# Four 32-row DMAs in place of one 128-row DMA for each 1 MiB unit of a weight stream

## The chip, the cores and the metric

The kernel runs on the 8 cores of one Trainium2 chip as one program. The metric is the device time of the slowest core in microseconds (us), for one launch. Every core holds 128 of the 1024 tokens, and a halo of 64 tokens that lie before them. There is no traffic between cores: each reads the whole set of weights for itself.

## The reference

One layer of an encoder block over x of 1024 tokens by 1024 features, in float32: a SwiGLU feed-forward, a mixer (windowed attention with sinks, and a short causal convolution, gated and merged), and a second SwiGLU. Each is scaled, shifted and gated by nine vectors that a linear map makes of silu(c), and each ends in a layer norm.

```python
mod = (silu(c) @ w_cond + b_cond).reshape(b, 9, d)      # sh1, sc1, g1, sh2, ...
h = x * (1 + sc1) + sh1
x = layer_norm(ALPHA * x + 0.5 * g1 * swiglu(h, ffn1_w1, ffn1_w3, ffn1_w2), ln1_g, ln1_b)
h = x * (1 + sc2) + sh2
x = layer_norm(ALPHA * x + g2 * hybrid_mixer(h, ...), ln2_g, ln2_b)
h = x * (1 + sc3) + sh3
x = layer_norm(ALPHA * x + 0.5 * g3 * swiglu(h, ffn2_w1, ffn2_w3, ffn2_w2), ln3_g, ln3_b)
```

## The kernel before

All weights are laid out by the host as one `stream` of 127 units. A unit is 128 rows (one per SBUF partition) of 2048 float32, so 8 KB a row and 1 MiB in all, contiguous in HBM. 91 units are weights and 36 are slices of `w_cond`; `STREAM` gives their order and `PLACE` the place of a unit in it.

SyncE (SP) loads the stream in that order. The buffer `raw` has `RAW_SLOTS = 9` slots of a unit each. `load_unit(s)` first waits, from the tenth unit on, until the unit that was in its slot has been used up (`unit_mm` counts weight units that TensorE has finished, `cond_done` the two products of a `w_cond` unit on VectorE). Then it starts one DMA of [128, 2048], which adds 16 to the semaphore `raw_in` of the slot when it has landed (L393). Between units, SP also issues the few other loads: `table` and `c_row` at the start, `x_t` behind unit 0, `pos` and `x_main` behind unit 16, `x_halo` behind unit 26. `x_halo` fills `xh`, 64 rows of 4 KB; `x_main` fills `xm`, 128 rows of 4 KB. All are on SP's one queue. The two stores of `out` come at the end.

Who uses a unit:

- A weight that is "split" (78 of the 91) is rounded by ScalarE to float32r into `w_hi` (`highs`, L768), then VectorE writes the rest, raw minus high, into `w_lo`, which lies over the same bytes as `raw` (`low`, L1042). TensorE then multiplies with both (`unit_tile` through `products` and `halo_products`, L420 to L427).
- A "plain" weight is multiplied by TensorE directly from `raw` (`plain_tile`, L439; `last_down_plain`, L529).
- A `w_cond` unit is multiplied by silu(c) and summed on VectorE (`cond_unit`, L1028).

Each of them waits once for the whole unit, with `wait_ge(raw_in[slot], 16 * (s // RAW_SLOTS + 1))`. The order of work on every engine is written out by hand, so a late unit holds its engine and what stands behind it.

Of the kernel before, what the change touches and what calls it, by code (L numbers as in the profile page):

```python
# [24 lines left out]
P = 128  # L25
# [28 lines left out]
UNIT = 2048  # L54
NB = 512
RAW_SLOTS = 9
WARM_UP = 3
SPLIT_SLOTS = 4
AHEAD = 2
# [56 lines left out]
def cond_blocks(c):  # L116

    if c < KD:
        return [(1, c), (0, c)]
    v, m = divmod(c - KD, KD // 2)  # L120
    return [(2 + v, 2 * m), (2 + v, 2 * m + 1)]
# [31 lines left out]
PLACE = {u: s for s, u in enumerate(STREAM)}  # L153
# [46 lines left out]
def encoder_block(nc, stream, c_row, x_t, x_main, x_halo, table, pos, out):  # L200
    with ExitStack() as ctx:
        def sem(name):
            return ctx.enter_context(nc.semaphore(name))
# [4 lines left out]
        def place(name, shape, dt=F32, offset=None):  # L208
            size = 4 * int(np.prod(shape[1:]))
            size += (-size) % 32  # L210
            if offset is None:
                offset = at[0]
                at[0] += size
            t = nc.alloc_sbuf_tensor_at(name, shape, dt, offset=offset)
            return t, offset + size

        raw, _ = place("raw", [P, RAW_SLOTS, UNIT])
        w_hi, _ = place("w_hi", [P, SPLIT_SLOTS, UNIT], F32R)

        w_lo, _ = place("w_lo", [P, RAW_SLOTS, UNIT], F32R, nc.sbuf_base + (-nc.sbuf_base) % 32)  # L220

# [94 lines left out]
        def hi_tile(w):  # L316

            i = SPLIT_NO[w]
            if SPLIT_SLOTS <= i < N_START:
                return hi_start[:, i - SPLIT_SLOTS, :]  # L320
            return w_hi[:, i % SPLIT_SLOTS, :]
# [6 lines left out]

        raw_in = [sem(f"raw_in{i}") for i in range(RAW_SLOTS)]
        tab_in, c_in = sem("tab_in"), sem("c_in")  # L330
# [52 lines left out]
        @block.sync  # L383
        def _(sp):
            def load_unit(s):

                if s >= RAW_SLOTS:
                    kind, n = STREAM[s - RAW_SLOTS]
                    if kind == "weight":
                        sp.wait_ge(unit_mm, n + 1)  # L390
                    else:
                        sp.wait_ge(cond_done, 2 * n + 2)
                sp.dma_start(raw[:, s % RAW_SLOTS, :], stream[s]).then_inc(raw_in[s % RAW_SLOTS], 16)  # L393

            sp.dma_start(tab[:, :], table).then_inc(tab_in, 16)
            sp.dma_start(silu_c[:, :], c_row.to_broadcast([P, D])).then_inc(c_in, 16)
            for s in range(len(STREAM)):
                load_unit(s)
                if s == 0:
                    sp.dma_start(h_full[:, :, :], x_t).then_inc(xt_in, 16)  # L400
                if s == len(START):
                    sp.dma_start(pos_i[:, :], pos).then_inc(pos_in, 16)
                    sp.dma_start(xm[:, :], x_main).then_inc(xm_in, 16)
                if s == len(START) + RAW_SLOTS + 1:

                    sp.wait_ge(unit_mm, N_START)
                    sp.dma_start(xh[:, :], x_halo).then_inc(xh_in, 16)

            for n in range(2):
                cols = slice(n * NB, (n + 1) * NB)  # L410
                sp.wait_ge(y_ready, n + 1)
                sp.dma_start(out[:, cols], xm[:, cols]).then_inc(stored, 16)
            sp.wait_ge(stored, 32)
# [3 lines left out]
        def _(pe):  # L417
# [15 lines left out]
            def plain_tile(w, kk, bank, k):  # L433

                s = PLACE[("weight", w)]
                slot = s % RAW_SLOTS
                if kk == 0:
                    pe.wait_ge(raw_in[slot], 16 * (s // RAW_SLOTS + 1))
                mm = pe.matmul(ps[:, bank, :], h_full[:, k, 0:P],  # L439
                               raw[:, slot, kk * NB:(kk + 1) * NB], start=(k == 0),  # L440
                               stop=(k == KD - 1))
                if kk == UNIT // NB - 1:
                    mm.then_inc(unit_mm, 1)
# [23 lines left out]
            def project_plain(units, bank, ready=None):  # L467

                depth = UNIT // NB
                for i, w in enumerate(units):  # L470
                    for kk in range(depth):
                        if ready is not None:
                            ready(i * depth + kk)
                        plain_tile(w, kk, bank, i * depth + kk)

            def project_own(units, bank):

                for i, w in enumerate(units):
                    for kk in range(UNIT // NB):
                        if w in PLAIN:  # L480
                            plain_tile(w, kk, bank, i * (UNIT // NB) + kk)
                        else:
                            unit_tile(units, i, kk, bank, NB, h_a, h_b, None)
# [37 lines left out]
            def last_down_plain():  # L521

                w = N_WEIGHTS - 1
                s = PLACE[("weight", w)]
                pe.wait_ge(g_ready, 2 * N_CHUNKS)
                pe.wait_ge(raw_in[s % RAW_SLOTS], 16 * (s // RAW_SLOTS + 1))
                for n in range(2):
                    for t in range(2):
                        mm = pe.matmul(ps[:, Y + n, :], g_t[:, t, :],  # L529
                                       raw[:, s % RAW_SLOTS, t * D + n * NB:t * D + (n + 1) * NB],  # L530
                                       start=False, stop=(t == 1))
                    mm.then_inc(y_half, 1)
# [12 lines left out]
            def ffn(f, ready):  # L545
# [7 lines left out]
                for k, j, part in FIRST_TILES[f]:  # L553
                    i, kk = divmod(k, UNIT // NB)
                    units, bank = ((gate[j], GATE_BANK[f][j]), (up[j], UP_BANK[f][j]))[part]
                    ready(k)
                    if units[i] in PLAIN:
                        plain_tile(units[i], kk, bank, k)
                    else:
                        unit_tile(units, i, kk, bank, NB, h_a, h_b, halo(bank))  # L560
# [37 lines left out]
                if f == 1:  # L598
                    last_down_plain()
                else:  # L600
                    down_unit(f, last, 0, halo=False)
                    down_unit(f, last - 1, 0, own=False)
                    down_unit(f, last - 1, 1, own=False)
                    down_unit(f, last, 0, own=False)
# [21 lines left out]

            pe.wait_ge(silu_c_done, 1)
            pe.wait_ge(rows_read, 4)
            pe.wait_ge(raw_in[PLACE[("weight", 0)]], 16)
            for _ in range(WARM_UP):  # L630
                pe.matmul(ps[:, UP_BANK[0][1], :], eye, silu_c[:, 0:NB], start=True, stop=True)
            pe.wait_ge(rows_read, N_ROWS)
# [122 lines left out]
        def _(act):  # L755
            split = 0

            def highs(upto):

                nonlocal split  # L760
                while split < len(SPLIT) and SPLIT[split] < upto:
                    s = PLACE[("weight", SPLIT[split])]
                    act.wait_ge(raw_in[s % RAW_SLOTS], 16 * (s // RAW_SLOTS + 1))
                    if split >= N_START:

                        before = split - (SPLIT_SLOTS if split >= N_START + SPLIT_SLOTS else N_START)
                        act.wait_ge(unit_mm, SPLIT[before] + 1)
                    act.activation(hi_tile(SPLIT[split]), raw[:, s % RAW_SLOTS, :], ACT.Copy)\  # L768
                        .then_inc(hi_done, 1)
                    split += 1  # L770
# [46 lines left out]
            def ffn(f):  # L817
                gate, up, down = FFN[f]
                first = TOGETHER[f]

                highs(gate[first][f] + 1)
                for j in range(first):
                    silu_gate(f, j)
                    if f == 0:
                        silu_halo(j)
                    highs(gate[first][-1] + 1 + f * AHEAD)
                for j in range(first):
                    read_g(f, j)
                    highs(gate[first][-1] + 1 + AHEAD)
# [177 lines left out]
        def _(dve):  # L1007
# [13 lines left out]
            def cond_unit(c):  # L1021

                s = PLACE[("cond", c)]
                slot = s % RAW_SLOTS
                dve.wait_ge(raw_in[slot], 16 * (s // RAW_SLOTS + 1))
                for n, (v, k) in enumerate(cond_blocks(c)):
                    row = raw[:, slot, n * D:(n + 1) * D]
                    dve.scalar_tensor_tensor(out=row, in0=row, scalar=1.0, in1=silu_c[:, :],  # L1028
                                             op0=ALU.mult, op1=ALU.mult,
                                             accum_out=mod[:, v, k:k + 1]).then_inc(cond_done, 1)  # L1030
# [508 lines left out]
```

## Time and profile before

| | |
|---|---|
| median of 3 runs | 433.58 us (431.01 to 433.78) |
| span of the profiled execution, slowest core (core 6) | 434.5 us |
| spans of the eight cores | 428.3 to 434.5 us |
| TensorE busy | 379.9 us, 87% |
| VectorE busy | 347.6 us, 80% |
| ScalarE busy | 223.0 us, 51% |
| bytes moved by DMA | 136.23 MB, mean 314 GB/s over the span |
| SP's queue, share of 16 DMA engines' span | 93.7% |

The profile is one execution. Its span, from the first to the last instruction of core 6, is 0.9 us above the median of the runs. A share of DMA is the time that packets took, over 16 engines and the span. In a short window a share can pass 100%, since a packet counts with its whole duration in the window where it starts.

### The profile page before, as it was taken

The page shows a single profiled execution, that of the slowest core. Times are in us where ns is not written, and L with a number is a line of the kernel's source. Part 1 is how long each engine was busy: PE and PEld are TensorE (multiplying, and loading weights), DVE is VectorE, ACT ScalarE, POOL GpSimd, SP SyncE. Part 2 cuts the span into 40 slices and gives each one's busy share as a digit, 9 for nine tenths or more (in the row PEclk, how much of TensorE's full clock was granted, in tenths as well). Part 3 has the DMA queues.
Part 4 walks back from the last instruction along what each step waited for, and adds up shares of the span by engine and source line. Part 5 has one row for each costly group of instructions (what it writes and reads, how often), then busy time and mean ns, then how long its engine had stood idle before and what let it go on. Part 6 is the DMA issues. An engine that isn't in the chain of part 4 may idle for free.

```text
span 434.5 us, 4379 instructions; the slowest of 8 cores (428.3 to 434.5 us)
## 1 busy us (share of the span) xinstructions
PE 379.9 (87%) x1670; PEld 284.9 (66%) x1670; DVE 347.6 (80%) x435; ACT 223.0 (51%) x242; POOL 0.2 (0%) x4
## 2 busy tenths in 40 slices
PE   5279699989996999999999999778599998969992
PEld 5147478768785788887477744566457786747770
DVE  0588776798789799896799689789769987868766
ACT  3444446652435355461555264667086756466640
POOL 0000000000000000000000000000000000000000
PEclk9799889999997999999999999899979999999997
DMA  8999998999999999999999999999999999999901
GB/s 194 328 340 332 339 307 294 310 344 324 324 348 338 333 344 336 342 325 296 330 342 298 330 336 341 343 342 344 333 345 300 321 341 343 343 340 330 354 38 48
DMA packets 19397, 136.23 MB, mean 314 GB/s; under 512 B 2288, under 2 KB 2416, under 8 KB 3120
## 3 DMA queue, kind: packets, MB, share of 16 engines
q1 hardware_dynamic: 19376, 135.96, 93.7%
q8 instruction: 13, 0.21, 0.2%
q14 instruction: 8, 0.07, 0.1%
HBM read 135.42 MB, written 0.52 MB: 313 GB/s over the span
## 4 chain that ended last, share of the span: by engine, by line
PE 48%; DMA 24%; DVE 19%; ACT 6%; issue 2%; SPq 1%; DVEq 0%; ACTq 0%
DMA raw<-stream 24%; PE ps L420 11%; PE ps L421 10%; PE ps L422 10%; DVE w_lo L1042 8%; PE ps L427 5%; PE ps L426 5%; DVE raw L1028 5%; PE ps L439 4%; ACT w_hi L768 3%; PE ps L492 1%; PE ps L537 1%; ACT h_full L912 1%; DVE pre L1213 0%; DVE stats L1216 0%
## 5 line engine op out<-in xcount | busy, mean ns | idle before, releaser
L1042 DVE TENSOR_TENSOR w_lo<-raw,w_hi 128x2048 fp32r<-128x2048 f32 x74 | 168.4, 2288 | 33.2 <-ACT w_hi L768 33.0
L768 ACT ACTIVATE w_hi<-raw 128x2048 fp32r<-128x2048 f32 x74 | 140.6, 1916 | 75.0 <-DMA raw<-stream 74.8
L1028 DVE SCALAR_TENSOR_TENSOR raw<-raw,silu_c 128x1024 f32<-128x1024 f32 x72 | 84.9, 1217 | 10.6 <-DMA raw<-stream 10.6
L420 PE MATMUL ps<-w_hi,h_a 128*128 128x512 f32 (+1 forms) x200 | 77.2, 386 | 7.8 <-DVE w_lo L1042 4.8
L422 PE MATMUL ps<-w_lo,h_a 128*128 128x512 f32 (+1 forms) x216 | 81.1, 375 | 0.0
L421 PE MATMUL ps<-w_hi,h_b 128*128 128x512 f32 (+1 forms) x200 | 74.3, 371 | 0.0
L420 PEld LDWEIGHTS ps<-w_hi,h_a 128*128 128x128 f32 x200 | 38.1, 190 | 20.2 <-DVE w_lo L1042 5.6
L422 PEld LDWEIGHTS ps<-w_lo,h_a 128*128 128x128 f32 x216 | 41.4, 192 | 7.5
L420 PE MATMUL ps<-w_hi,g_a 128*128 128x512 f32 x84 | 35.2, 419 | 11.5 <-DVE w_lo L1042 11.0
L427 PE MATMUL ps<-w_lo,h_a 128*128 128x512 f32 (+1 forms) x120 | 45.1, 376 | 0.0
L439 PE MATMUL ps<-raw,h_full 128*128 128x512 f32 x96 | 44.3, 616 | 0.7 <-ACT h_full L867 0.7
L421 PEld LDWEIGHTS ps<-w_hi,h_b 128*128 128x128 f32 x200 | 38.1, 191 | 5.8 <-issue 0.2
L426 PE MATMUL ps<-w_hi,h_a 128*128 128x512 f32 (+1 forms) x104 | 38.0, 365 | 0.0
L421 PE MATMUL ps<-w_hi,g_b 128*128 128x512 f32 x84 | 33.9, 403 | 0.0
L422 PE MATMUL ps<-w_lo,g_a 128*128 128x512 f32 x84 | 33.7, 402 | 0.0
L439 PEld LDWEIGHTS ps<-raw,h_full 128*128 128x128 f32 x96 | 18.5, 197 | 22.5 <-issue 19.4
L420 PEld LDWEIGHTS ps<-w_hi,g_a 128*128 128x128 f32 x84 | 16.1, 192 | 19.2 <-issue 15.1
L427 PEld LDWEIGHTS ps<-w_lo,h_a 128*128 128x128 f32 x120 | 22.9, 191 | 4.0
L426 PEld LDWEIGHTS ps<-w_hi,h_a 128*128 128x128 f32 x104 | 19.6, 189 | 3.2
L422 PEld LDWEIGHTS ps<-w_lo,g_a 128*128 128x128 f32 x84 | 16.2, 193 | 4.0
L884 ACT ACTIVATE h_full<-h_full,coef 128x192 f32<-128x192 f32 x8 | 4.4, 548 | 27.9 <-DVE coef L1035 27.9
L421 PEld LDWEIGHTS ps<-w_hi,g_b 128*128 128x128 f32 x84 | 16.2, 193 | 3.2
(199 smaller groups left out, 405.1 us busy)
## 6 DMA issues: line engine op xcount, KB each, us to landing
raw<-stream SPq DMA_DIRECT2D x127, 1024.0 KB, 16.8
h_full<-x_t SPq DMA_DIRECT2D x1, 768.0 KB, 11.6
silu_c<-c_row SPq DMA_DIRECT2D x1, 512.0 KB, 6.9
xm<-x_main SPq DMA_DIRECT2D x1, 512.0 KB, 18.7
out<-xm SPq DMA_DIRECT2D x2, 256.0 KB, 2.1
xh<-x_halo SPq DMA_DIRECT2D x1, 256.0 KB, 18.5
tab<-table SPq DMA_DIRECT2D x1, 151.5 KB, 2.7
pos_i<-pos SPq DMA_DIRECT2D x1, 1.0 KB, 16.9
```

The source lines that it names most:

```text
L420: pe.matmul(dst, a, hi, start=first, stop=False)
L421: pe.matmul(dst, b, hi, start=False, stop=False)
L422: return pe.matmul(dst, a, lo, start=False, stop=last)
L426: pe.matmul(dst, a, hi, start=first, stop=False)
L427: return pe.matmul(dst, a, lo, start=False, stop=last)
L439: mm = pe.matmul(ps[:, bank, :], h_full[:, k, 0:P], raw[:, slot, kk * NB:(kk + 1) * NB], start=(k == 0), stop=(k == KD - 1))
L492: mm = pe.transpose(ps[:, TURN_BANK[f][j], cols], g[:, cols], eye)
L537: mm = pe.transpose(ps[:, bank + k // 4, (k % 4) * P:(k % 4 + 1) * P], col[:, k:k + 1].broadcast_to([P, P]), eye)
L768: act.activation(hi_tile(SPLIT[split]), raw[:, s % RAW_SLOTS, :], ACT.Copy)\
L884: act.activation(h_full[:, k, :], h_full[:, k, :], ACT.Identity, bias=coef0[:, 0, k:k + 1], scale=coef0[:, 1, k:k + 1])\
L1028: dve.scalar_tensor_tensor(out=row, in0=row, scalar=1.0, in1=silu_c[:, :], op0=ALU.mult, op1=ALU.mult, accum_out=mod[:, v, k:k + 1]).then_ ...
L1042: dve.tensor_tensor(w_lo[:, slot, :], raw[:, slot, :], hi_tile(w).bitcast(F32), ALU.subtract)\
```

## The change

`load_unit` starts four DMAs of [32, 2048] where it started one of [128, 2048]. All four add 16 to the same semaphore, so a whole unit is now 64, and every wait for a unit asks for 64 times the round. Nothing else is changed: the order of the stream, the nine slots, the wait ahead of a slot's reuse, and all work on the other engines.

```diff
 RAW_SLOTS = 9
+BAND_ROWS = 32
+UNIT_IN = 16 * P // BAND_ROWS
...
-                sp.dma_start(raw[:, s % RAW_SLOTS, :], stream[s]).then_inc(raw_in[s % RAW_SLOTS], 16)
+                for first in range(0, P, BAND_ROWS):
+                    rows = slice(first, first + BAND_ROWS)
+                    sp.dma_start(raw[rows, s % RAW_SLOTS, :], stream[s, rows, :])\
+                        .then_inc(raw_in[s % RAW_SLOTS], 16)
...
-                    pe.wait_ge(raw_in[slot], 16 * (s // RAW_SLOTS + 1))
+                    pe.wait_ge(raw_in[slot], UNIT_IN * (s // RAW_SLOTS + 1))
...
-            pe.wait_ge(raw_in[PLACE[("weight", 0)]], 16)
+            pe.wait_ge(raw_in[PLACE[("weight", 0)]], UNIT_IN)
...
-                    act.wait_ge(raw_in[s % RAW_SLOTS], 16 * (s // RAW_SLOTS + 1))
+                    act.wait_ge(raw_in[s % RAW_SLOTS], UNIT_IN * (s // RAW_SLOTS + 1))
...
-                dve.wait_ge(raw_in[slot], 16 * (s // RAW_SLOTS + 1))
+                dve.wait_ge(raw_in[slot], UNIT_IN * (s // RAW_SLOTS + 1))
```

## Rows read from the trace of the kernel before

**Rows 1.** Spans of the cores: us, mean granted TensorE clock.

```profile
core 2: 428.3 us, clock 0.960
...
core 6: 434.5 us, clock 0.959
```

**Rows 2.** The page: DMA share and GB/s in 40 slices, and the packets.

```profile
DMA  8999998999999999999999999999999999999901
GB/s 194 328 340 332 339 307 294 310 344 324 324 348 338 333 344 336 342 325 296 330 342 298 330 336 341 343 342 344 333 345 300 321 341 343 343 340 330 354 38 48
DMA packets 19397, 136.23 MB, mean 314 GB/s; under 512 B 2288, under 2 KB 2416, under 8 KB 3120
```

**Rows 3.** Stretches: us; PE, PEld, DVE, ACT, POOL busy; PEclk, DMA share, GB/s.

```profile
120.00:160.00 40.00, 36.19 (x152) 29.19 (x151) 34.49 (x51) 16.60 (x17) 0.00 (x0) 0.91 1.00 343
...
360.00:400.00 40.00, 33.64 (x144) 25.39 (x143) 31.56 (x20) 24.73 (x16) 0.00 (x0) 1.00 1.00 340
...
412.00:434.50 22.50, 13.79 (x71) 10.17 (x69) 15.35 (x21) 6.49 (x8) 0.00 (x0) 0.90 0.14 56
```

**Rows 4.** Waits: who waited for whom, us in total, times, longest.

```profile
ACT w_hi L768 <- DMA raw<-stream: 74.8, 42, 7.2
DVE w_lo L1042 <- ACT w_hi L768: 33.0, 36, 2.5
...
DVE raw L1028 <- DMA raw<-stream: 10.6, 2, 8.1
```

**Rows 5.** SP's own waits, the same columns.

```profile
SPq L393 <- PE ps L427: 181.3, 37, 19.5
SPq L393 <- PE ps L422: 97.7, 32, 6.1
```

**Rows 6.** The chain that ended last, by engine, share of the span.

```profile
PE 48%; DMA 24%; DVE 19%; ACT 6%; issue 2%; SPq 1%; DVEq 0%; ACTq 0%
```

**Rows 7.** DMA issues: engine, count, KB each, us from issue to landing.

```profile
raw<-stream SPq DMA_DIRECT2D x127, 1024.0 KB, 16.8
...
xm<-x_main SPq DMA_DIRECT2D x1, 512.0 KB, 18.7
...
xh<-x_halo SPq DMA_DIRECT2D x1, 256.0 KB, 18.5
```

**Rows 8.** Line L393: ns of an issue, minimum, median, maximum; first and last start.

```profile
L393 SPq DMA_DIRECT2D raw<-stream x127: 327/328/1193, 1.6 to 396.7; - x127
```

**Rows 9.** SP in time: start, us, what.

```profile
1.65 0.42 SPq L393 DMA_DIRECT2D raw<-stream  x1
2.11 0.43 SPq L400 DMA_DIRECT2D h_full<-x_t  x1
2.59 6.01 SPq L393 DMA_DIRECT2D raw<-stream  x8
```

**Rows 10.** DMA view, core 6, 2 to 414 us: packets and bytes; SP's queue, share.

```profile
DMA packets 19067, 135.58 MB, mean 329 GB/s; under 512 B 2250, under 2 KB 2354, under 8 KB 2802
...
q1 hardware_dynamic: 19046, 135.30, 98.4%
```

**Rows 11.** The same, core 6, 102 to 105 us: 128-row units alone.

```profile
DMA packets 166, 1.20 MB, mean 401 GB/s; under 512 B 20, under 2 KB 20, under 8 KB 20
```

**Rows 12.** The same, core 6, 62.5 to 66.1 us: the packets of xm.

```profile
DMA packets 350, 1.05 MB, mean 293 GB/s; under 512 B 158, under 2 KB 158, under 8 KB 285
...
q1 hardware_dynamic: 350, 1.05, 91.3%
```

**Rows 13.** The same, core 6, 97.3 to 100.3 us: the packets of xh.

```profile
DMA packets 157, 0.77 MB, mean 257 GB/s; under 512 B 31, under 2 KB 31, under 8 KB 95
...
q1 hardware_dynamic: 157, 0.77, 107.2%
```

**Rows 14.** The same, core 2, 95.2 to 98.2 us: the packets of xh.

```profile
DMA packets 155, 0.76 MB, mean 254 GB/s; under 512 B 30, under 2 KB 30, under 8 KB 94
```

More of the change, by code:

```diff
@@ L525, in last_down_plain @@
                 pe.wait_ge(g_ready, 2 * N_CHUNKS)
-                pe.wait_ge(raw_in[s % RAW_SLOTS], 16 * (s // RAW_SLOTS + 1))
+                pe.wait_ge(raw_in[s % RAW_SLOTS], UNIT_IN * (s // RAW_SLOTS + 1))
                 for n in range(2):
```

## The prediction

> **What bounds the kernel now.** I read the views in this order: cores, slices of the page, stretches, waits, chain, and then the DMA view in short windows.
>
> The cores lie within 6.2 us of each other at one clock [rows 1], so one core tells the story. In the slices the DMA engines are busy 90% or more almost from the first slice to the 38th, at about 340 GB/s where nothing disturbs them, and then nearly nothing is left to move [rows 2]. So the stream of weights ends near 414 us, and the last 20 us are arithmetic without loads: the stretch from 412 us on has a DMA share of 0.14 [rows 3]. Taken from 2 to 414 us, 135.58 MB pass at 329 GB/s and the queue's packets fill 98.4% of the 16 engines' time [rows 10]. There is next to no slack in that stretch: time that a packet gains in length has nowhere to hide.
>
> TensorE and VectorE are not far behind. In the two stretches shown they are busy 33.6 to 36.2 and 31.6 to 34.5 of 40 us [rows 3]. The waits say which of the two sides is late: ScalarE waits 74.8 us for units to land, and VectorE 10.6 us for its own [rows 4]. SP on the other hand waits long for slots (181.3 and 97.7 us) [rows 5], while a unit takes 16.8 us from issue to landing [rows 7] against 412/127 = 3.24 us between units. So about five units stand in the queue at any time: SP's waits are for the far end of a long queue and don't starve the engines. The chain of waits gives TensorE 48% and DMA 24% of the span [rows 6]; it follows whichever was later at each step, and with the DMA engines full the two are balanced. Slower arithmetic would cost something here, slower loads cost nearly their full amount.
>
> **The change part by part.**
>
> *SP issues 508 DMAs in place of 127.* One issue takes 328 ns at the median and 1193 ns at most [rows 8]; when the first nine units go out with nothing to wait for, eight take 6.01 us, 0.75 us each [rows 9]. Four cost 1.3 to 3.0 us a unit, under the 3.24 us between units. The last band of a unit starts three issues later, 1.0 to 2.3 us, and the queue of 16.8 us hides that. Without that cover, which is only at the very start, it would cost three issues of 0.46 us (2.11 less 1.65) [rows 9], 1.4 us. There the engines have other bytes to move. I take 0; the bounds are 0 and 1.4 us.
>
> *More end-of-DMA packets.* The page counts 2288 packets under 512 B. There are 135 DMAs, and 135 x 16 + 128 rows of `pos` is exactly 2288 [rows 2], so each DMA has one small packet on each of 16 engines. 381 more DMAs mean 381 more on every engine. The nearest price: in the window with xm and `pos`, 350 packets, 158 of them small, took 0.913 x 16 x 3.6 = 52.6 us of engine time for 1.05 MB [rows 12]. At the stream's mean, 0.984 x 16 x 412 / 135.30 = 47.9 us per MB [rows 10], that is 50.3 us. The excess of 2.3 us over 158 is at most 15 ns each, and 381 of them 5.7 us. The lower bound is 0, if they fall into stalls. I take 3 us.
>
> *The waits* of TensorE, ScalarE and VectorE ask for 64 in place of 16. They are as many as before and stand in the same places: 0. None is for a part of a unit, so a band that lands early helps nobody.
>
> *The rows of a DMA.* This is the term that decides. The bytes and the 8 KB packets are the same, but each DMA covers 32 partitions instead of 128, with two rows for each of 16 engines. The trace has no such load. It has one that covers 64: `xh`. The stretch in which its packets move is slow on core 6, 257 GB/s at a share of 107.2% [rows 13], and so on core 2, 254 GB/s [rows 14]. The engines are not idle there, their packets are longer. A smaller packet is no explanation: xm has the same 4 KB rows, but 128 of them, and moves at 293 GB/s with the engines only 91.3% busy and 127 more small packets among them [rows 12 and 13]. Two microseconds after xh, with 128-row units alone, the same engines reach 401 GB/s [rows 11]. So a byte takes 401/257 = 1.56 times as long beside the 64-row load as at the engines' best: as if half of the packets took twice as long.
>
> The Trainium skill, "SBUF — State Buffer", section "Door 1: The DMA port swizzle", speaks against this change. By it 16 ports lead into the SBUF, partitions 0 to 31 reach only 8 of them, and 0 to 63 the same 8; it states 189 GB/s for 1 MiB on 32 partitions, against 328 on 128. The slow stretch of the 64-row load agrees in direction [rows 13]. By its 189 GB/s the stream would take 135.58/0.189 = 717 us and the kernel about 740 us; the sum below goes by the rows instead.
>
> How slow all-banded units are has two bounds. None of the packets meets another: 329 GB/s as now [rows 10]. Every packet takes twice its shortest time: 401/2 = 200 GB/s. The nearest row is 257, and half of the packets doubled gives 401/1.5 = 267. Four bands of a unit are in flight one behind the other, and each engine drifts through them at its own pace, so some engines are on other bands than their neighbours: half is the value without preference. I take 260 GB/s, between 254 and 267.
>
> *The sum.* At 260 GB/s the 135.58 MB take 521.5 us instead of 412: +109.5 us. With 3 us of small packets the span becomes 434.5 + 109.5 + 3 = 547.0 us. The profiled span is 0.9 us above the median, so the forecast is 546 us. The tail of 20 us stays. All arithmetic is then faster than the loads: a unit comes every 521.5/127 = 4.1 us, and what is late next is again ScalarE behind the landing.
>
> **The rivals.**
>
> *Lockstep.* The 16 engines stay together, all on the same band, and every packet doubles. 135.58/0.200 = 677 us, so 434.5 + 265 = 700 us; with 227 GB/s, halfway from 254, it is 597 us and 620. For it: all four bands enter the queue back to back, with equal work for every engine. Against it: stalls differ between engines, and the 64-row load's stretch showed 1.56 and not 2. Its place is 620 to 700 us. The same page's section "Can I just issue two DMAs to hit both halves?" says that two such loads at once brought only 6% over one; no run here shows that.
>
> *No change, the other side.* Rows could be given to engines so that no two meet, or the slow stretch of xh could be a chance of that moment. Then only small packets are added: 434 to 440 us. For it: the work of each engine stays equal. Against it: the slow stretch on two cores [rows 13, 14]. It decides if the rate stays above 325 GB/s (135.58/0.325 = 417 us, 5 us more than now).
>
> *SP becomes the bound.* If each issue takes the longest one seen, 1193 ns, four are 4.8 us a unit, 127 units 606 us and the kernel about 629. For it: bursts of issues ran at 0.75 us. Against it: the median of 328 ns, and a quarter of the rows in each.
>
> *Faster.* If shorter DMAs kept the engines nearer to their best, 401 GB/s, the loads would take 338 us and TensorE with its 380 us of work would set the end, near 415 us. Nothing in the rows speaks for it.
>
> **How the numbers follow.** Forecast 0.69, lockstep 0.13, no change 0.11, SP 0.04, faster 0.03. The forecast's own range is 485 us (the rate of the xm stretch, 293 GB/s: 463 us, 51 more) to 620 us. The whole range is 437 to 650: it takes in the upper half of "no change" and the lower part of lockstep, and leaves out faster (0.03), half of "no change" (0.055) and the longer lockstep (0.08), 0.165 together. About 1% is what a measurement of this kernel can tell from no change. Faster by more than that has 0.03, within it 0.11, slower 0.86.
>
> **What would show it.** In the changed kernel the page should show the DMA share at 9 in all slices of a longer stream, but some 260 GB/s in them; 2288 + 6096 small packets; ScalarE's wait for units grown from 74.8 us by most of the 110; SP's waits for slots shorter than the added time explains, with issues still near 0.33 us. SP-bound would show gaps in the DMA share and back-to-back issues on SP. Lockstep would show 200 to 227 GB/s at a full share. The forecast is wrong in its main step if GB/s stays near 340 in the undisturbed slices. A TensorE that idles more could also run at a lower granted clock (0.91 in a stretch with waits [rows 3]); it would add only where its work outlasts 4.1 us a unit.

## The result, and the profile after

The changed kernel takes 603.41 us at the median against 433.68 us of the kernel before on the same chip, a ratio of 1.392 (95% interval 1.383 to 1.400). Ratios, here and below, leave out executions in which the cores of one die ran longer at a lower granted clock. The profiled execution spans 597.3 us on its slowest core, 162.8 us more than the 434.5 us before [rows 1].

The cores no longer lie together (spans and clocks):

```profile
core 0: 541.9 us, clock 0.905
core 1: 539.0 us, clock 0.900
...
core 7: 597.3 us, clock 0.876
```

The page of the slowest core: DMA share and GB/s in 40 slices, packets, and the chain that ended last by engine.

```profile
DMA  8999999999999999999999999999999999999970
GB/s 203 227 224 228 226 232 228 230 226 228 233 230 231 227 231 234 235 230 229 231 238 237 238 237 234 234 234 237 235 235 238 237 238 245 255 254 256 256 191 35
DMA packets 25496, 136.28 MB, mean 228 GB/s; under 512 B 8384, under 2 KB 8512, under 8 KB 9216
...
DMA 61%; PE 18%; SPq 8%; DVE 6%; ACT 3%; issue 3%; DVEq 0%; ACTq 0%
```

The DMA engines are as full as before [rows 2], but where 340 GB/s passed there are now 224 to 238, and 256 at the end. The small packets are 2288 + 6096 = 8384, to the packet. DMA has grown from 24% of the chain [rows 6] to 61%.

The same core in stretches (us; PE, PEld, DVE, ACT, POOL busy; PEclk, DMA share, GB/s), the last one around the end of the stream:

```profile
100.00:200.00 100.00, 75.58 (x290) 58.49 (x291) 62.20 (x81) 34.73 (x31) 0.00 (x0) 0.88 1.02 229
...
500.00:575.00 75.00, 52.99 (x223) 40.42 (x222) 43.45 (x28) 34.60 (x22) 0.00 (x0) 0.91 1.02 254
575.00:597.30 22.30, 12.21 (x56) 8.31 (x55) 14.69 (x19) 5.65 (x8) 0.00 (x0) 0.89 0.22 66
```

The last stretch still holds the end of the stream, as its counterpart before did [rows 3]. By the packets' records in the two traces the last unit has landed at 580.7 us, and at 415.8 us before. The tail behind it is 16.6 us where it was 18.7. So the whole loss lies in the stream. Over 2 to 575 us the DMA view has:

```profile
DMA packets 24998, 134.78 MB, mean 235 GB/s; under 512 B 8284, under 2 KB 8385, under 8 KB 8833
...
q1 hardware_dynamic: 24975, 134.49, 101.9%
```

That is 235 GB/s against 329 [rows 10], at a full share both times (above 100% over so long a stretch, the records of an engine's packets overlap a little). The waits say who pays:

```profile
ACT w_hi L773 <- DMA raw<-stream: 243.4, 69, 9.7
```

ScalarE's wait for landings has grown by 168.6 us [rows 4], which is the loss and a little more. TensorE idles between units, and the mean granted clock of the slowest core has gone from 0.959 [rows 1] to 0.876. It is busy for 425.4 us in place of 379.9 and still waits.

A core that ends early, core 1, shows what the slowest core hides. Its slices:

```profile
GB/s 198 223 232 230 234 233 221 232 234 233 232 235 235 237 239 236 240 243 242 250 247 251 255 254 249 269 282 306 317 320 309 317 329 312 288 319 328 335 131 39
```

and two of its stretches, columns as above:

```profile
100.00:200.00 100.00, 78.64 (x304) 60.88 (x302) 64.36 (x81) 36.08 (x34) 0.00 (x0) 0.88 1.02 235
...
400.00:500.00 100.00, 85.64 (x334) 62.89 (x333) 78.12 (x73) 53.39 (x42) 0.00 (x0) 0.93 1.02 315
```

All cores begin alike, at 211 to 234 GB/s in the second to sixth slices. Some rise to 300 and more later, with the same kind of DMA, and some hardly do. Which ones do differs between executions: in two others of this kernel, core 7 ended at 544.2 and 554.6 us, and core 5 (600.6) and core 6 (602.6) were the last. The metric takes the slowest core, here the one that rises least.

### The profile page after: what moved, and what is told of

Its sections match the earlier page's. It is cut to its first block, busy times and chain, and to the rows that moved or that the text cites. A ratio compares the mean times of both kernels' runs of the same rounds, so it can differ in the third digit from the quotient of the medians.

```text
span 597.3 us, 4760 instructions; the slowest of 8 cores (539.0 to 597.3 us)
## 1 busy us (share of the span) xinstructions
PE 425.4 (71%) x1670; PEld 310.6 (52%) x1670; DVE 351.9 (59%) x435; ACT 224.9 (38%) x242; POOL 0.2 (0%) x4
## 2 busy tenths in 40 slices
DMA packets 25496, 136.28 MB, mean 228 GB/s; under 512 B 8384, under 2 KB 8512, under 8 KB 9216
## 4 chain that ended last, share of the span: by engine, by line
DMA 61%; PE 18%; SPq 8%; DVE 6%; ACT 3%; issue 3%; DVEq 0%; ACTq 0%
DMA raw<-stream 61%; SPq L397 8%; PE ps L425 4%; PE ps L426 3%; PE ps L427 3%; DVE w_lo L1047 3%; ACT w_hi L773 3%; PE ps L444 2%; PE ps L432 2%; PE ps L431 2%; DVE raw L1033 1%; PE ps L534 0%; DVE pre L1437 0%; DVE pre L1218 0%; DVE stats L1221 0%
## 5 line engine op out<-in xcount | busy, mean ns | idle before, releaser
L425 PE MATMUL ps<-w_hi,h_a 128*128 128x512 f32 (+1 forms) x200 | 84.7, 424 | 64.3 <-DVE w_lo L1047 47.4
L427 PE MATMUL ps<-w_lo,h_a 128*128 128x512 f32 (+1 forms) x216 | 86.1, 399 | 0.0
L425 PEld LDWEIGHTS ps<-w_hi,h_a 128*128 128x128 f32 x200 | 41.4, 207 | 83.9 <-DVE w_lo L1047 35.0
L426 PE MATMUL ps<-w_hi,h_b 128*128 128x512 f32 (+1 forms) x200 | 79.6, 398 | 0.0
L425 PE MATMUL ps<-w_hi,g_a 128*128 128x512 f32 x84 | 39.0, 464 | 33.7 <-DVE w_lo L1047 30.2
L444 PE MATMUL ps<-raw,h_full 128*128 128x512 f32 x96 | 50.2, 678 | 14.0 <-DMA raw<-stream 13.2
L427 PEld LDWEIGHTS ps<-w_lo,h_a 128*128 128x128 f32 x216 | 45.1, 209 | 8.8
L432 PE MATMUL ps<-w_lo,h_a 128*128 128x512 f32 (+1 forms) x120 | 48.5, 404 | 0.0
L426 PEld LDWEIGHTS ps<-w_hi,h_b 128*128 128x128 f32 x200 | 41.9, 210 | 6.1 <-issue 0.2
L431 PE MATMUL ps<-w_hi,h_a 128*128 128x512 f32 (+1 forms) x104 | 41.5, 399 | 0.0
L426 PE MATMUL ps<-w_hi,g_b 128*128 128x512 f32 x84 | 37.5, 447 | 0.0
L427 PE MATMUL ps<-w_lo,g_a 128*128 128x512 f32 x84 | 37.0, 440 | 0.0
L432 PEld LDWEIGHTS ps<-w_lo,h_a 128*128 128x128 f32 x120 | 25.6, 214 | 4.9
L431 PEld LDWEIGHTS ps<-w_hi,h_a 128*128 128x128 f32 x104 | 22.2, 214 | 4.1
```

The source lines that it names most:

```text
L425: pe.matmul(dst, a, hi, start=first, stop=False)
L426: pe.matmul(dst, b, hi, start=False, stop=False)
L427: return pe.matmul(dst, a, lo, start=False, stop=last)
L431: pe.matmul(dst, a, hi, start=first, stop=False)
L432: return pe.matmul(dst, a, lo, start=False, stop=last)
L444: mm = pe.matmul(ps[:, bank, :], h_full[:, k, 0:P], raw[:, slot, kk * NB:(kk + 1) * NB], start=(k == 0), stop=(k == KD - 1))
```

## The experiments

Two theories stood against each other. Theory A, that of the forecast: it matters which partitions one DMA covers, because its 16 engines get in each other's way on a narrow part of the SBUF. Theory B: it matters how many DMAs there are (issues on SP, completions, small packets).

**The same number of DMAs, spread over all partitions.** The whole difference to the changed kernel:

```diff
-                for first in range(0, P, BAND_ROWS):
-                    rows = slice(first, first + BAND_ROWS)
+                for first in range(P // BAND_ROWS):
+                    rows = slice(first, P, P // BAND_ROWS)
```

> Four DMAs a unit, of 32 rows each as in the changed kernel, but every fourth partition (0, 4, 8, ... then 1, 5, 9, ...), so that each DMA is spread over the whole SBUF. Same number of DMAs, same 8 KB packets, same rows per engine. Theory A: faster than the changed kernel, 434 to 520 us; the upper part if two engines still meet on one part. Theory B, or if only the count of rows in a DMA matters: about 600 us.

It takes 444.96 us against 444.06 of the kernel before on the chip of this run, a ratio of 1.004 (1.0005 to 1.0078). Its page, GB/s and packets:

```profile
GB/s 215 333 338 332 343 319 239 315 323 330 334 344 337 323 346 329 322 340 234 325 333 267 320 343 334 345 338 329 323 334 271 320 336 346 348 337 327 319 67 47
DMA packets 25496, 136.28 MB, mean 308 GB/s; under 512 B 8384, under 2 KB 8512, under 8 KB 9216
```

ScalarE's wait for units:

```profile
ACT w_hi L773 <- DMA raw<-stream: 47.5, 27, 6.1
```

SP's issue line (ns: minimum, median, maximum):

```profile
L397 SPq DMA_DIRECT2D raw<-stream x508: 468/579/1492, 1.6 to 406.2; - x170
```

The packets are the same in number and size as in the changed kernel, to the last one, there are 508 issues again, and each is slower than there. The rate is that of the kernel before. Theory B has fallen: its whole price, issues and small packets together, is 0.9 us at the medians, at most 0.8%.

**The same number, all partitions, a quarter of the columns.**

```diff
-                    rows = slice(first, first + BAND_ROWS)
-                    sp.dma_start(raw[rows, s % RAW_SLOTS, :], stream[s, rows, :])
+                    cols = slice(first, first + NB)
+                    sp.dma_start(raw[:, s % RAW_SLOTS, cols], stream[s, :, cols])
```

> Four DMAs a unit as in the changed kernel, but each covers all 128 partitions and a quarter of the columns (2 KB a row). Theory A (a DMA of few adjacent partitions makes the 16 engines get in each other's way): the loss of 170 us is gone, 434 to 460 us, at most some 3% for shorter packets, and about 320 GB/s from the first slices on. Theory B (the number of DMAs costs: 508 issues on SP, 381 more small packets on each engine): about 600 us, as the changed kernel.

474.15 us against the same 444.06, ratio 1.068 (1.062 to 1.074), above the 434 to 460 expected. The rate no longer begins at 220, as theory A has it, but this shape has a price of its own that I had put at 3%. Its data packets are of 2 KB, four for each one of 8 KB (74264 packets in all, nearly all under 8 KB), the 2 KB pieces lie 8 KB apart in HBM, and the slices seldom reach 340:

```profile
GB/s 212 260 292 285 321 300 220 273 326 300 315 278 341 316 275 340 292 286 329 295 297 301 307 343 303 314 331 288 330 311 229 304 309 325 328 316 328 337 39 44
DMA packets 74264, 136.28 MB, mean 288 GB/s; under 512 B 8384, under 2 KB 8512, under 8 KB 74240
```

**Two DMAs of 64 adjacent rows.** Only `BAND_ROWS = 64` differs from the changed kernel.

> Two DMAs a unit, of rows 0 to 63 and 64 to 127. Theory A, in the form in which 64 adjacent partitions are no wider a way than 32 (the packets beside the 64-row load of the kernel before were slow): as the changed kernel, 560 to 620 us, 220 to 235 GB/s at the start. Theory A in a form in which the width grows with the partitions: half the loss, near 500 us. Theory B (the number of DMAs): 127 more DMAs in place of 381, a third of the loss, near 490 us.

587.9 us in the profiled execution; the other three times are 600.5 to 612.2, where the kernel before takes 444.06. No ratio was formed. Half as many DMAs and twice the partitions bring neither the 500 us of a width that grows nor theory B's 490:

```profile
GB/s 211 224 223 223 225 222 235 228 229 227 228 228 228 226 226 228 227 229 231 229 232 233 236 237 237 239 250 253 258 265 260 265 267 264 273 272 269 274 152 36
```

So the price hardly falls with the width of a band: 64 adjacent partitions are about as narrow as 32 (side by side in the next run). That answers to `xh`, whose 64 rows made the slow stretch [rows 13].

**The shapes side by side, loads alone.** SP loads 18 units in each of seven shapes through the nine slots, `for load in (whole, rows32, rows64, cols512, step4, rows16, step2)`.

> All arithmetic is left out: only the stream is loaded, 18 units in each of seven shapes, one after the other, each stage waiting for its last landing. In order: one DMA of 128 rows; four of 32 adjacent rows; two of 64 adjacent rows; four of 128 rows by 512 columns; four of 32 rows at step 4; eight of 16 adjacent rows; two of 64 rows at step 2. Theory A: about 340 or more, 210 to 230, 210 to 230, 320 or more, 300 or more, 100 to 120 and 300 or more GB/s. Theory B: 340, then falling with the number of DMAs: two 310, four 230 whatever their shape, eight 150.

Stretches of core 1 within the seven stages, in that order (us; POOL busy; PEclk; DMA share; GB/s):

```profile
8.00:62.00 54.00, 0.00 (x0) 1.00 1.00 338
66.00:151.00 85.00, 0.00 (x0) 1.00 1.02 220
156.00:240.00 84.00, 0.00 (x0) 1.00 1.02 222
245.00:307.00 62.00, 0.00 (x0) 1.00 0.97 302
312.00:366.00 54.00, 0.00 (x0) 1.00 0.99 335
371.00:514.00 143.00, 0.00 (x0) 1.00 1.03 129
519.00:574.00 55.00, 0.00 (x0) 1.00 0.99 338
```

Every spread shape with 8 KB rows runs at 335 to 338, like whole units. 32 and 64 adjacent rows run at 220 and 222, 16 adjacent rows at 129. The columns lose a tenth here. Theory A tells right in all seven stages which are slow; its numbers missed by a little in three (338 for 340 or more, 302 for 320 or more, 129 for 100 to 120). Eight DMAs a unit at theory B's 150 is near the 129, but four at step 4 refute it.

The trace holds the duration of every packet, and these show what the rates average over. On core 1, an 8 KB packet takes 309 ns at the median in the stage of whole units, and also at steps 4 and 2. With 32 adjacent rows the median is 605 ns, nine tenths lie between 547 and 648 ns, and 10 of 2284 are under 350 ns. With 64 rows the median is 614 ns, with 16 rows 1005 ns. So it isn't that half of a band's packets are slow: nearly every one takes about twice the 309 ns. The rate falls to 65% and not to half, because some packets of whole units are slow too: their mean is 385 ns, that of the 32-row bands 599. In the changed kernel, core 7 from 100 to 200 us, the median is 582 ns, and no 8 KB packet is under 450 ns.

The Trainium skill, "SBUF — State Buffer", section "Door 1: The DMA port swizzle", has 32 and 64 partitions alike on 8 of 16 ports, at 189 and 196 GB/s for transfers of 1 MiB and with the same limit of about 218 GB/s for longer ones. The trace agrees that they are alike: in a full queue they reach 220 and 222 GB/s.

**HBM side or SBUF side?** Adjacent partitions were so far also adjacent rows in HBM. Here the two are set apart: `dma_start(raw[to[i], slot, :], stream[s, of[i], :])`, with `to` and `of` each either adjacent or spread.

> All arithmetic is left out, as in the two runs of loads before it: 18 units in each of seven stages. A band of 32 adjacent partitions is also a band of 32 adjacent rows of the unit in HBM, so the runs so far don't say on which side its price arises. Here the two sides are told apart (the data lands in other rows than the kernel's). In order: adjacent rows to adjacent partitions, 32 (known: 218 to 222 GB/s); every fourth row of HBM to 32 adjacent partitions; 32 adjacent rows to every fourth partition; every eighth row to 16 adjacent partitions; 16 adjacent rows to every eighth partition; bands of 32 adjacent on two queues at once, SP with partitions 0 to 63 and ACT with 64 to 127; the same with every fourth row and partition. Theory A, SBUF side: 220, 220, 320 or more, 130, 250 or more, 300 or more, 320 or more. Theory A, HBM side: 220, 320 or more, 220, 250 or more, 130, 220 or a little more, 320 or more.

Core 2, the seven stages in the order of the expectation, the same columns:

```profile
8.00:88.00 80.00, 0.00 (x0) 1.00 1.02 222
94.00:176.00 82.00, 0.00 (x0) 1.00 1.02 222
182.00:239.00 57.00, 0.00 (x0) 1.00 0.98 319
244.00:382.00 138.00, 0.00 (x0) 1.00 1.02 135
387.00:477.00 90.00, 0.00 (x0) 1.00 0.72 204
482.00:559.00 77.00, 0.00 (x0) 1.00 1.02 238
564.00:618.00 54.00, 0.00 (x0) 1.00 0.97 326
```

Spreading the source changes nothing (222 and 222); spreading the destination brings 319. It is the SBUF side. The fifth stage missed its 250. Its share is only 0.72, so the engines idle: an issue takes 589 ns at the median in that stage and one starts every 0.63 us (112 from 399.6 to 470.0 us), so eight a unit take 5.1 us, as long as 1.05 MB at 204 GB/s. There SP is the bound. The sixth stage missed as well: two queues, one for each half of the partitions, have 238 GB/s here and 234 to 278 on the other cores, where 300 or more was expected.

**Order of the bands.** `for first in (0, 64, 32, 96)` in place of `range(0, P, BAND_ROWS)`.

> The changed kernel with the four bands of a unit issued in the order 0, 64, 32, 96 in place of 0, 32, 64, 96. Number, size and rows of the DMAs are the same. Theory A with step: still in step at the start, 200 to 230 GB/s, but a drift of two packets, not four, takes two engines apart, so the rise to 300 comes sooner: 500 to 570 us. Theory A without step, and the theory that the number of DMAs costs: 590 to 610 us, as the changed kernel.

572.05 us against 440.24 of the kernel before on the chip of this run, ratio 1.296 (1.290 to 1.302). Slowest core, core 4:

```profile
GB/s 195 235 238 238 238 238 237 240 247 240 249 248 249 243 247 255 257 248 248 251 259 256 249 249 249 252 251 253 249 244 245 245 248 250 252 248 244 246 171 37
```

It begins at 235 to 240 instead of 225 and never passes 259. The other order helps by some 7% against the changed kernel's ratio of 1.392; the two ran on different chips, but in the next run, side by side, it is 232 against 218 GB/s. The time is a little above the 500 to 570 expected. The early rise that should have brought it is absent on this core, but not on all: in the same execution core 7 ended at 474.6 us. A stretch of core 7 (columns as for the changed kernel):

```profile
120.00:237.00 117.00, 112.54 (x522) 87.09 (x521) 99.45 (x137) 57.00 (x66) 0.00 (x0) 0.99 1.02 341
```

For 117 us its bands of 32 adjacent rows pass at 341 GB/s, the rate of whole units, and its 8 KB packets take 385 ns at the median. So a band of 32 partitions isn't slow in itself: the same DMAs are slow or not, by something else that differs between cores and executions.

**Are the engines in step?** The first try at giving 8 of the 16 engines a lead:

```diff
+                for i in range(times):
+                    r = slice(8 * i, 8 * i + rows)
+                    sp.dma_start(pad[r, :], stream[0, r, :]).then_inc(pad_in, 16)
                 for _ in range(18):
```

> All arithmetic is left out, as in the run of loads before it: 18 units in each of seven stages. What is asked is whether the bands are slow because the 16 engines go through them in step. Some stages begin with a few loads of 8 rows of 8 KB, which, if a load of 8 rows is spread over 8 engines, give those engines a head of one packet each, so that the others run ahead. In order: four bands of 32 in ascending order (218 to 222 GB/s seen before); the same behind four loads of 8 rows (half of a unit's packets as lead); the same behind four loads of 4 rows; bands in the order 0, 64, 32, 96; that order behind two loads of 8 rows; two bands of 64 behind four loads of 8 rows; whole units. Theory A with step (engines that are on the same 64 partitions at the same time share the way, and a lead of half a unit ends that): 220, 320 or more, about 260, 220, 320 or more, 320 or more, 340 GB/s, provided that the engines that share a part are not among the same 8. Theory A without step (a band of 32 partitions is slow in itself): about 220 in the first six stages.

Core 4, stages two to five (32 rows behind four loads of 8 rows, behind four of 4 rows; the order 0, 64, 32, 96 without and with a lead):

```profile
98.00:182.00 84.00, 0.00 (x0) 1.00 1.01 216
192.00:276.00 84.00, 0.00 (x0) 1.00 1.01 217
280.00:358.00 78.00, 0.00 (x0) 1.00 1.02 232
366.00:440.00 74.00, 0.00 (x0) 1.00 1.02 232
```

The first stage, without a lead, has 218. No lead changed anything. The next run used more and other leads, before halves of 64 rows:

> All arithmetic is left out, as in the runs of loads before it: 18 units in each of seven stages, every unit as two bands of 64 adjacent partitions. Ahead of the stages stand 0, 1, 2, 3, 6, 8 and 12 loads of 8 rows (one in 16 partitions), which the run with leads showed as 8 packets each, so one packet on each of 8 engines. A band gives each engine 4 packets, so the two groups of 8 engines should come to lie on different halves at some of these leads and on the same half at others. Theory with step: 218 to 222 GB/s without a lead, and at least one of the six leads above 300 GB/s, others between. Theory without step, or if the engines fall back into step, or if the engines that share a part are both in the same group of 8: 216 to 235 GB/s in all seven.

Core 1, all seven stages between the dips:

```profile
GB/s 166 217 220 218 217 151 225 223 222 220 222 151 223 224 224 224 159 218 219 217 221 219 144 222 222 222 222 204 153 218 217 217 220 162 168 219 218 222 217 183
```

Nothing again, but both runs have a fault that this one made plain: twelve leads took SP 7.43 us to issue, 0.62 us each, into an empty queue, and a packet is done in about that time. The lead was gone before the bands came. So a third run puts the leads behind 8 units that are still in the queue:

> As the run with leads before it, which put the leads into an empty queue, where one issue took 0.62 us and the packets were gone before the bands came. Here they are issued behind the first 8 of the 18 units of a stage, with 8 units still in the queue, so that 8 engines really fall behind. Every unit is two bands of 64 adjacent partitions; all arithmetic is left out. Leads in order: none; 1, 2, 4, 6 and 8 loads of 8 rows; 4 loads of 4 rows. A band is 4 packets on each engine. Theory with step: 220 GB/s throughout in the first stage and in the first half of each; behind the lead of 4 packets above 300 GB/s, behind 2 and 6 about 260, behind 1 about 235, behind 8 (a whole unit) 220 again, behind 4 loads of 4 rows about 260. Theory without step, or if the engines fall back: 216 to 235 GB/s in all.

Core 3, stages without a lead, and behind 2, 4 and 8 loads of 8 rows (second halves of the stages, the lead included):

```profile
10.00:95.00 85.00, 0.00 (x0) 1.00 1.00 214
...
215.00:275.00 60.00, 0.00 (x0) 1.00 1.01 216
310.00:366.00 56.00, 0.00 (x0) 1.00 1.02 210
...
505.00:555.00 50.00, 0.00 (x0) 1.00 1.02 203
```

The leads bring nothing. "In step" has not been shown. It would fit two facts: nearly all packets of a band are slow together, and core 7 above escaped for a while. The leads don't refute it either: if the engines that share a part are both among the same 8, no such load can part them, and no run here could choose engines one by one.

**Does the rate rise by itself?** 126 units in bands of 32, one after the other, `for _ in range(126)`.

> All arithmetic is left out, as in the runs of loads before it: 126 units, each as four bands of 32 adjacent partitions, in one go and without a stop. In the changed kernel the cores begin at 205 to 235 GB/s and some rise to 290 to 335 later. If that rise comes from the stream alone (engines drifting apart in a full queue), it shows here too: 220 GB/s at first and over 250 on some cores in the last third, 480 to 570 us. If it needs what the arithmetic does to the stream (late slots, short queues, other loads between units), the rate stays at 216 to 225 GB/s to the end and the time is near 132.1 MB / 0.22 = 600 us.

Core 2, the slowest, in thirds:

```profile
10.00:200.00 190.00, 0.00 (x0) 1.00 1.02 218
200.00:400.00 200.00, 0.00 (x0) 1.00 1.02 218
400.00:600.00 200.00, 0.00 (x0) 1.00 1.02 218
```

It doesn't, on any of the eight cores (215 to 224 GB/s in the slices between the first and the last, spans 608.5 to 617.3 us). So what lifts some cores of the kernel to 335 is something that the kernel has and the loads alone have not.

**Is it the length of the queue?** SP lets 2, 3, 4, 5 or 6 banded units stand in the queue, then 3 or 5 whole ones: `sp.wait_ge(raw_in[old], 16 * count[old])` for the unit that many before.

> All arithmetic is left out, as in the runs of loads before it: 18 units in each of seven stages, and SP lets only so many units stand in the queue: 2, 3, 4, 5 and 6 with four bands of 32 adjacent partitions, then 3 and 5 with whole units. Nine bands-units in the queue gave 216 to 223 GB/s to the end; in the kernel, whose slots come late at times, cores rise to 335. If it is the short queue that lifts the rate, the stages with 2 and 3 units should lie above those with 5 and 6, over 240 GB/s; if the queue's depth is not the reason, 2 units are at or below 220 (the landing of one is waited for), and 3 to 6 are all at 215 to 225. Whole units: 300 or more with 3, 330 or more with 5.

Core 7, the seven stages between the dips:

```profile
GB/s 170 220 219 220 220 221 174 220 214 219 217 216 183 219 221 221 221 223 194 211 222 221 221 222 221 187 215 218 221 214 218 193 318 346 350 264 301 345 350 278
```

220 at every length for bands, 340 to 350 for whole units even with three in the queue. The length is not what lifts it. What does is still open.

## Why the prediction was right, and what was mis-sized

**Bound and place: right.** The stream filled the DMA engines to 98.4%, and the time that packets gained had nowhere to hide. The whole loss of 162.8 us lies before the end of the stream, the tail behind the last unit is no longer than before (16.6 us against 18.7), and the wait that grew is ScalarE's.

**The term that decides: right in kind, shown by experiment.** The forecast read it from one 64-row load. As many DMAs on spread partitions cost 0.4%, 64 adjacent rows cost as much as 32 (222 and 220 GB/s), and the side is the SBUF's.

**Its size: too small.** The step that failed is "half is the value without preference", and with it the 260 GB/s. It supposed that the engines drift through the bands, so that only half of the packets meet another. The packets' records show otherwise: with bands alone nearly all take about 605 ns in place of 309, and the rate is 215 to 224 GB/s without end. In the kernel's slowest core it is 235. The forecast's own sum with that gives 135.58/0.235 = 577 us, 165 more than 412, and with 3 us of small packets 434.5 + 165 + 3 = 602, near the span of 597.3.

The 257 GB/s of the slow stretch was no nearest row for the banded stream, because 128-row units were in flight beside the one 64-row load: 18 of the 62 packets of 8 KB in that window [rows 13] took under 350 ns, so "as if half" described the mixture. Also, the kernel's time is its slowest core's. That cores 0 and 1 ended at 541.9 and 539.0 us, close to the forecast of 546, is luck and no support for 260 GB/s: they began as low as the others and rose late.

**Lockstep: the rival that came nearer.** It had every packet doubled, and 620 to 700 us. The doubling is what the packets show at first on every core (medians of 567 to 599 ns from 20 to 100 us); whether it comes from engines in step is not shown. Its floor of 200 GB/s, half of 401, was too low: twice 309 ns on 16 engines is 16 x 8192 / 618 = 212 GB/s, and the measured floor is 215 to 224. (By its own terms 135.58/0.200 is 678 us, not 677.) At 220, 135.58 MB take 616 us and the kernel would take 639. The kernel stayed below that: its slowest core had 229 GB/s from 100 to 200 us and 254 from 500 to 575, and the forecast has no rate that rises. The range of 437 to 650 held the result, and would have held 639 too.

**Small packets and issues: small, as said.** I took 3 us and 0; the kernel with spread bands shows 0.9 us for both together. SP's issues did not stay at 0.33 us: 419 ns at the median and up to 5039 ns,

```profile
L397 SPq DMA_DIRECT2D raw<-stream x508: 310/419/5039, 1.6 to 553.1; - x170
```

and SPq has 8% of the chain. With 579 ns a piece the spread bands are only 0.4% slower than whole units, so the issues are not the cause, and SP as the bound has fallen. That the slow queue stretches them is likely, but not shown. A unit now takes four issues of 0.42 us, 1.7 us, against 4.5 us between units (573/127).

**The signs.** A full share, the count of small packets and shorter waits of SP for slots (284.8 us in all, 337.7 before) came as written. ScalarE's wait grew as foretold, but by 168.6 us and not by most of 110. GB/s in the slices was the sign that told the miss.

## What to carry to other kernels

Where loads are the bound, look at which partitions one DMA covers, not only at how many bytes it moves: with loads alone, bands of 16, 32 or 64 adjacent partitions cost a third of the rate or more, while 32 rows at step 4 and 64 at step 2 cost next to nothing. If a tile must be loaded in parts, cut it so that each part still touches the whole range of partitions and keeps long rows; cut by columns into rows of 2 KB, this kernel lost 6.8%. When a rate is read from one odd transfer amid others, expect that a full stream of such transfers can be worse, look at the durations of its packets and not only at the mean rate, and take the slowest core, not the typical one.

## What was not expected of the hardware

- Nearly every packet of a band of 32 adjacent partitions takes about twice its shortest time (605 ns against 309), not half of them. 16 adjacent partitions are at 129 GB/s, above the 100 to 120 expected.
- The same bands can run at the rate of whole units: 341 GB/s for 117 us on one core.
- The price is on the destination's side alone: 222 GB/s with the source spread, 319 with the destination spread.
- Banded loads by themselves keep 215 to 224 GB/s for 600 us with nine units in the queue, and about 220 with 2 to 6. In the kernel cores climb to between 256 and 337 at different times. No run here explains the climb; leads for half of the engines and short queues did not bring it about.
- Rows of 2 KB in place of 8 KB cost the kernel 6.8%, and 302 GB/s in place of 338 with loads alone.
- An issue for spread partitions takes SP 579 ns at the median; eight of them a unit (589 ns) were enough to make SP the bound at 204 GB/s.
